# The set-up of a two-layer decoder trunk: new order, finer waits, and part of it moved into the first stages

## The edit

- GpSimd makes the identity first, then the row of angular rates and the constants, and only then issues transfers: the gains of the second layer, the forget bias and the sinks. The sinks come as rows (`sink_row`), and VectorE copies them into the strided `head_sink`.
- ScalarE issues the positions, the gains of the first layer and the compression offsets, ahead of its first copy. Each group has a semaphore of its own; before, all shared `s_rows` and the first transposition and the first cast waited for the whole of it.
- TensorE runs the product of the angles, then the transpositions of x, then those of the gains. It waits for x alone (`s_in` 16), not for x and the memory.
- The memory is loaded after the first weights. Its squares are taken by ScalarE in the first pre-norm, its scaling, transpositions and copies in the `nsa` units 0 to 3 (`memory_scaled`, `memory_turns`, `memory_turned`; ScalarE in place of VectorE, two chunks in one bank). Buffers are laid out anew so that these tiles live on.
- The reduction of the angles goes through VectorE two steps after each chunk of the first pre-norm, and ScalarE takes cos and sin after its last chunk.

```diff
@@ sync
-            sp.dma_start(mem_in[:, :, :], ...).then_inc(s_in, 16)      # second transfer of all
+                if l == 0:                                               # behind the "misc" weights
+                    sp.dma_start(mem_in[:, :, :], ...).then_inc(s_mem_in, 16)
@@ gpsimd
-                for name, vec in (("mix_pre", mix_norm_pre), ...):
-                    for l in range(L):
-                        pool.dma_start(gain_rows[r:r + n, :], ...).then_inc(s_rows, 16)
-                for h in range(KVH):
-                    pool.dma_start(pe_rows[...], ...).then_inc(s_rows, 16)
-                pool.dma_start(pos_int[:, 0:S], ...).then_inc(s_rows, 16)
-                pool.dma_start(pos_int[:, S:S + NT], ...).then_inc(s_rows, 16)
-                pool.dma_start(f_bias[:, :], ...).then_inc(s_rows, 16)
-                pool.dma_start(head_sink[:, :, 1],
-                               swa_sinks....to_broadcast([P, L * H])).then_inc(s_rows, 16)
+            pool.memset(ident[:, :], 0.0).then_inc(s_clear, 1)
+            pool.wait_ge(s_clear, 1)
+            pool.affine_select(out=ident[:, :], ...).then_inc(s_ident, 1)
...
+            pool.memset(pick[:, :].bitcast(F32), 0.0).then_inc(s_const, 1)
+                for name, vec in GAIN_VECS:
+                    pool.dma_start(gain_rows[r:r + n, :], vec[1]....).then_inc(s_gain_next, 16)
+                pool.dma_start(f_bias[:, :], ...).then_inc(s_sink, 16)
+                pool.dma_start(sink_row[:, :], swa_sinks....to_broadcast([P, L * H])).then_inc(s_sink, 16)
...
-            pool.wait_ge(s_mem, 3 + MT + KT)
-            pool.dma_start(mem_hat, mem_t[:, :, :]).then_inc(s_mem_out, 16)
-            pool.wait_ge(s_mem_out, 16)
+                if l == 0:                                               # behind the first power() of the layer
+                    pool.wait_ge(s_mem, KT // 2)
+                    pool.dma_start(mem_hat, mem_t[:, :, :]).then_inc(s_mem_out, 16)
@@ scalar
+                act.dma_start(pos_int[:, 0:S], ...).then_inc(s_pos, 16)
+                act.dma_start(pos_int[:, S:S + NT], ...).then_inc(s_pos, 16)
+                for name, vec in GAIN_VECS:
+                    act.dma_start(gain_rows[...], vec[0]....).then_inc(s_gain_rows, 16)
+                for h in range(KVH):
+                    act.dma_start(pe_rows[...], ...).then_inc(s_gain_rows, 16)
...
-            act.wait_ge(s_reduced, 1)                                    # cos and sin, ahead of the layers
-                next_unit(l, "misc", 0, 0)
-                act.wait_ge(w_used, unit_at(l, UB["misc"], 0) + 2)
+                act.wait_ge(s_gains, 2)
                 for c in range(KT):
                     gained_chunk(l, "mix_pre", c)
+                    if c == 1:
+                        next_unit(l, "misc", 0, 0)
+                    if l == 0 and c in (3, 4):
+                        memory_square(c - 3)
+                if l == 0:
+                    angle_tables()
                 copy_rows(l, "mix_pre")
                 for k in range(len(NSA_AT)):
                     next_unit(l, "nsa", k, 0)
+                    if l == 0 and k == 0:
+                        memory_scaled(0)
+                        memory_scaled(1)
+                    if l == 0 and k in (2, 3):
+                        memory_turned(2 * k - 4)
+                        memory_turned(2 * k - 3)
@@ tensor
-            pe.wait_ge(s_const, 7)
-            pe.wait_ge(s_rows, 16 * (2 * len(GAINS) + KVH + 4))
-            nc.tensor.transpose(turn[0][:, 0:L * NG], gain_rows[:, :], ...)
-            pe.wait_ge(s_in, 32)
+            pe.wait_ge(s_cast, 1)
+            nc.tensor.matmul(o_acc[1][0:R_END, :], inv_row[:, 0:R_END], pos_row[0:1, 0:S], ...)
+            pe.wait_ge(s_in, 16)
             for c in range(KT):
                 ...                                                      # transpositions of x
-            pe.wait_ge(s_mem, 3 + MT)
-            for c in range(KT):
-                ...                                                      # transpositions of the memory
+            nc.tensor.transpose(RBC[:, 0:L * NG], gain_rows[:, :], ...)
+            nc.tensor.transpose(RBC[:, P:P + L * 2 * CMP_LEN], pe_rows[:, :], ...)
...
                         whole_unit(l, "nsa", k, 0, gained_rhs)
+                    if l == 0 and k in (1, 2):
+                        memory_turns(2 * k - 2)
@@ vector
-            ...                                                          # memory: squares, scaling, copies; angles
                     for c in range(KT):
                         gained_rest(l, "mix_pre", c)
+                        for _ in range(2):
+                            next(angles, None)                           # one step of the reduction
+                        if c == 6:
+                            dve.wait_ge(s_mem_square, MT)
+                            nc.vector.tensor_scalar(mem_ms[:, 1, :], mem_ms[:, 0, :], 1.0 / D, EPS, ...)
```

More of the change, by code:

```diff
@@ L299, in build @@
         o_acc = [ctx.enter_context(nc.psum_tensor(f"o_acc{k}", [P, S], F32)) for k in range(2)]
+        with ExitStack() as memory:
+            mem_t = sb("mem_t", [P, KT, M], F32, memory)
+            sb("mem_gap", [P, 2, NT, BW], F32, memory)
+            mem_in = sb("mem_in", [P, MT, D], F32, memory)
         with ExitStack() as st:
@@ L318, in build @@
                 pos_row = sb("pos_row", [P, S + NT], F32, setup)
-                inv_row = sb("inv_row", [1, R_END], F32, setup)
+                inv_row = sb("inv_row", [1, P], F32, setup)
+                sink_row = sb("sink_row", [P, L * H], F32, setup)
+                sb("setup_gap", [P, 8 * S - 3 * P - 2 * (S + NT) - L * H], F32, setup)
                 ang = sb("ang", [R_END, 3, S], F32, setup)
@@ L432, in build @@
         s_const = sem("s_const")
+        s_clear = sem("s_clear")
+        s_ident = sem("s_ident")
         s_in = sem("s_in")
-        s_rows = sem("s_rows")
+        s_mem_in = sem("s_mem_in")
+        s_gain_rows = sem("s_gain_rows")
+        s_gain_next = sem("s_gain_next")
+        s_pos = sem("s_pos")
+        s_sink = sem("s_sink")
+        s_cast = sem("s_cast")
+        s_gain_turned = sem("s_gain_turned")
+        s_gains = sem("s_gains")
         s_dve = sem("s_dve")
@@ L444, in build @@
         s_mem_rstd = sem("s_mem_rstd")
+        s_mem_square = sem("s_mem_square")
+        s_mem_mean = sem("s_mem_mean")
+        s_mem_scaled = sem("s_mem_scaled")
         s_mem_turned = sem("s_mem_turned")
@@ L526, in build @@
         FF_UNITS = [8, 8, FK - 16]
+        GAIN_VECS = [("mix_pre", mix_norm_pre), ("mix_post", mix_norm_post), ("xa_pre", xa_norm_pre),
+                     ("mem", xa_mem_norm), ("xa_post", xa_norm_post), ("ffn_pre", ffn_norm_pre),
+                     ("ffn_post", ffn_norm_post), ("mlaq", mla_q_norm), ("mlakv", mla_kv_norm)]
         block = ctx.enter_context(nc.Block())
@@ L566, in _ @@
                         sp.dma_start(s3[:, :, to:to + ROT // 2], w_in_v[l, :, :, c:c + ROT // 2]).then_inc(misc_raw, 16)
+                if l == 0:
+                    sp.dma_start(mem_in[:, :, :], mem[0].rearrange("(t p) d -> p t d", p=P)).then_inc(s_mem_in, 16)
                 def w_cols(view, name, c0):
@@ L631, in _ @@
             pool.memset(w_f32[:, 0, :], 0.0).then_inc(s_slot, 1)
[L633 to L637, removed]
-                    for l in range(L):
-                        r = l * NG + GB[name]
-                        pool.dma_start(gain_rows[r:r + n, :], vec[l].rearrange("(k p) -> k p", p=P)).then_inc(s_rows, 16)
-                for h in range(KVH):
[L642 to L646, removed]
-                pool.dma_start(head_sink[:, :, 1],
[L648 to L651, removed]
+            pool.memset(ident[:, :], 0.0).then_inc(s_clear, 1)
+            pool.wait_ge(s_clear, 1)
+            pool.affine_select(out=ident[:, :], in_=ident[:, :], compare_op=ALU.not_equal, fill=1.0, base=0,
+                               pattern=[[-1, P]], channel_multiplier=1).then_inc(s_ident, 1)
             pool.memset(inv_row[:, 0:R_R], 0.0)
@@ L657, in _ @@
             pool.memset(ones[:, :], 1.0)
+            pool.memset(pick[:, :].bitcast(F32), 0.0).then_inc(s_const, 1)
+            with nc.allow_non_contiguous_dma(reason="small inputs"):
+                for name, vec in GAIN_VECS:
+                    n = vec.shape[1] // P
+                    r = NG + GB[name]
+                    pool.dma_start(gain_rows[r:r + n, :], vec[1].rearrange("(k p) -> k p", p=P)).then_inc(s_gain_next, 16)
+                pool.dma_start(f_bias[:, :], fox_f_bias.rearrange("l h -> h l")).then_inc(s_sink, 16)
+                pool.dma_start(sink_row[:, :],
+                               swa_sinks.rearrange("(o l) h -> o (l h)", o=1).to_broadcast([P, L * H])).then_inc(s_sink, 16)
+            pool.memset(mask[:, :], 0.0).then_inc(s_clear, 1)
+            pool.memset(row_sees[:, :], 1.0).then_inc(s_clear, 1)
```

(154 more changed lines are left out.)

3 lines of the change are left out of this document (removed).

## The computation

```python
def rmsnorm(x, g):
    y = xf * lax.rsqrt(jnp.mean(xf * xf, axis=-1, keepdims=True) + NORM_EPS)
    return (y * g.astype(jnp.float32)).astype(x.dtype)
...
for l in range(DEPTH):                                  # 2
    h = rmsnorm(x, mix_norm_pre[l])                     # x: (1, 512, 1024)
    (nq, nkc, ..., ff) = split_columns(h @ w_in[l])
    # nsa_mixer, banded_attention(..., swa_sinks[l]), mla_mixer(..., rope(., pos)), fox_mixer
    merged = sum(jax.nn.sigmoid(h @ w_gate[l, i]) * (y @ w_branch[l, i]) for i, y in enumerate(branches))
    x = x + rmsnorm(merged @ w_out[l], mix_norm_post[l])
    hx = rmsnorm(x, xa_norm_pre[l])                     # mem: (1, 256, 1024)
    y = memory_cross_attention(hx, rmsnorm(mem, xa_mem_norm[l]), xa_w_q[l], xa_w_kv[l], xa_w_o[l])
    ...
```

## The kernel as it stood

| what | value |
| --- | --- |
| median of 3 runs | 2662.3 us (2659.16 to 2665.31) |
| profiled execution: its own time, its span | 2658.14 us, 2656.4 us |
| TensorE busy | 2468.6 us (93%) |
| VectorE, ScalarE, GpSimd busy | 1511.3 us, 1129.1 us, 113.7 us |
| TensorE busy in 0 to 20, 20 to 40, 40 to 60, 60 to 80, 80 to 100 us | 0.00, 3.97, 8.87, 9.05, 17.87 us |
| granted clock of TensorE in the same stretches | 1.00, 1.00, 0.81, 0.50, 0.92 |

### Profiler output for the unedited kernel

The page is one execution under the profiler, slowest core; times in us unless marked ns, Lnnn a source line. Parts: engine busy times, 40 slices in busy tenths (PEclk is TensorE's granted clock), DMA queues, the critical chain, the costliest instruction groups (busy, mean ns, idle before and its releaser), DMA issues.

```text
span 2656.4 us, 38023 instructions
## 1 busy us (share of the span) xinstructions
PE 2468.6 (93%) x13452; PEld 2044.0 (77%) x13452; DVE 1511.3 (57%) x3252; ACT 1129.1 (43%) x2257; POOL 113.7 (4%) x191
## 2 busy tenths in 40 slices
PE   1899999899999899999999998989999998999998
PEld 1788777688787778888878876867878786888886
DVE  3557867574475645553246687756727646555423
ACT  1435646463464542222233564636436445322222
POOL 3000000000001010000010000000000011000000
PEclk8899999899999889999989999989999998999999
DMA  4222112213214103333322201222231321233332
GB/s 83 72 78 75 33 58 71 56 49 81 70 49 134 57 25 95 97 100 89 96 69 79 92 28 52 63 54 63 65 87 49 111 87 33 71 95 95 98 92 71
DMA packets 343362, 193.98 MB, mean 73 GB/s; under 512 B 29276, under 2 KB 338640, under 8 KB 342576
## 3 DMA queue, kind: packets, MB, share of 16 engines
q1 hardware_dynamic: 340512, 178.02, 23.4%
q0 software_dynamic: 2704, 14.03, 2.1%
HBM read 184.69 MB, written 7.34 MB: 72 GB/s over the span
## 4 chain that ended last, share of the span: by engine, by line
PE 81%; DVE 8%; issue 4%; ACT 4%; DMA 2%; POOL 1%; DVEq 0%; POOLq 0%; ACTq 0%; SPq 0%
PE acc L1162 64%; PE o_acc L1162 5%; PE turn L1331 3%; PE scores L1162 3%; PE scores L1218 2%; ACT w_hi L757 1%; DVE ring L1895 1%; DVE w_lo L1637 1%; PE scores L1316 1%; DVE p_lo L1736 1%; DMA head_sink<-in_swa_sinks_dram 1%; PE o_acc L1240 1%; PE scores L1233 1%; PE scores L1317 1%; PE scores L1376 1%
## 5 line engine op out<-in xcount | busy, mean ns | idle before, releaser
L1637 DVE TENSOR_TENSOR w_lo<-w_f,w_hi 128x1024 fp32r<-128x1024 f32 x336 | 411.6, 1225 | 562.7 <-ACT w_hi L757 562.4
L1162 PE MATMUL acc<-h_hi,w_hi 128*128 128x512 f32 x1712 | 682.5, 399 | 10.8 <-DVE h_lo L1677 4.8
L1162 PE MATMUL acc<-h_lo,w_hi 128*128 128x512 f32 x1712 | 675.5, 395 | 0.0
L1162 PE MATMUL acc<-h_hi,w_lo 128*128 128x512 f32 x1712 | 675.4, 394 | 0.0
L757 ACT ACTIVATE w_hi<-w_f 128x1024 fp32r<-128x1024 f32 x336 | 353.6, 1053 | 265.8 <-PE acc L1162 255.3
L1162 PEld LDWEIGHTS acc<-h_hi,w_hi 128*128 128x128 f32 x1712 | 325.4, 190 | 73.3 <-issue 8.5
L1162 PEld LDWEIGHTS acc<-h_hi,w_lo 128*128 128x128 f32 x1712 | 325.3, 190 | 67.8
L1162 PEld LDWEIGHTS acc<-h_lo,w_hi 128*128 128x128 f32 x1712 | 325.5, 190 | 59.7
L810 ACT ACTIVATE p_hi<-turn 128x128 fp32r<-128x128 f32 (+3 forms) x356 | 149.6, 420 | 272.5 <-PE turn L1331 271.5
L1736 DVE TENSOR_TENSOR p_lo<-turn,p_hi 128x128 fp32r<-128x128 f32 (+3 forms) x356 | 165.8, 466 | 74.5 <-ACT p_hi L810 73.3
L898 ACT ACTIVATE ring<-ring,neg_max 128x128 f32<-128x128 f32 (+2 forms) x352 | 188.8, 536 | 38.6 <-DVE neg_max L1895 37.8
(11 more groups left out here) (313 smaller groups left out, 3759.1 us busy)
## 6 DMA issues: line engine op xcount, KB each, us to landing
w_f<-in_ffn_w_in_dram SPq DMA_DIRECT2D x88, 512.0 KB, 3.8
w_f<-in_w_gate_dram SPq DMA_DIRECT2D x64, 512.0 KB, 3.9
w_f<-in_w_in_dram SPq DMA_DIRECT2D x62, 512.0 KB, 3.8
w_f<-in_w_branch_dram SPq DMA_DIRECT2D x32, 512.0 KB, 3.5
w_f<-in_ffn_w_out_dram SPq DMA_DIRECT2D x32, 512.0 KB, 4.1
w_f<-in_w_out_dram SPq DMA_DIRECT2D x16, 512.0 KB, 4.1
w_f<-in_ffn_w_out_dram SPq DMA_DIRECT2D x16, 384.0 KB, 3.3
x_spill<-trunk POOLq DMA_DIRECT2D x2, 2048.0 KB, 7.7
```

Source lines behind the costliest of these rows:

```text
L1162: ins = nc.tensor.matmul(dst, a, b, start=(n == 0 and not added), stop=(n == count - 1))
L1637: nc.vector.tensor_tensor(w_lo[:, u % 2, :], w_f32[:, u % 2, :], w_hi[:, u % 2, :].bitcast(F32), ALU.subtract).then_inc(w_ready, 1)
```

## Timing with the edit

Run time went down by 1.6%.

The kernel after takes 2618.73 us (median of 4 runs, 2618.02 to 2622.67); the kernel before 2660.73 us (median of 4, 2658.99 to 2665.31). The ratio is 0.9838, with a 95% interval of 0.9819 to 0.9856: 42 us, or 1.6%, faster; the interval stands for 38 to 48 us.

What follows compares the result with a forecast made beforehand. The prediction took a serial set-up chain, not TensorE, as the bound where the change acts: 50.3 us saved, less 4.5 for the memory's transpositions and 1 for slips, 2662.3 - 45 = 2617 us, 8 times in 10 between 2609 and 2629.

Steps and rivals of the forecast that it cites:

- The set-up is a serial chain: Before the first pre-norm: shared wait until 35.9 us for the sinks (transfer 21.76 us), then x, memory, angles; pre-norm at 70.95 us.
- x lands at 8.9 us: Set-up after the change: x issued at about 0.8 us lands 8.1 us later, positions there by then; pre-norm starts near 20.6 us.
- The 3.3 us: Just ahead of the first pre-norm: gains, first weight split and first chunk take 3.3 us, the same as before.
- 4.5 us come back for the memory's transpositions: Between the units of a stage bounded by TensorE: the memory's transpositions now stand there and cost 4.5 us of TensorE.
- 1 us of slips: First pre-norm: squares and angle steps fit mostly into idle time of ScalarE and VectorE; slips cost 1 us.
- The sum: Whole kernel: 50.3 us saved at the start, less 4.5 and 1, about 45 us; from 2662.3 to 2617 us.
- The way to the slower side: Set-up: thirteen ScalarE issues stall 5.66 us each, pre-norm near 84 us, kernel about 2681 us; slower by over 0.2%: 0.02.

## Looking back

### Why the prediction held, and which of its terms were off

The kernel is 42 us faster because the first pre-norm, from which TensorE is nearly always busy, starts 46.3 us earlier (24.67 us instead of 70.95), and 4.3 us of that are given back by the end of the first stage behind it. Three parts make up the gain, each the difference of two measured kernels at the same mark, the end of the first layer's last `nsa` unit (163.93 us before, 121.98 after), taken in this order:

| step from kernel to kernel | start of the pre-norm | mark | gain at the mark |
| --- | --- | --- | --- |
| before | 70.95 us | 163.93 us | |
| before, with the sinks alone loaded as rows | 54.87 us | 147.45 us | 16.5 us |
| after, with memory and angles alone put back in front | 44.78 us | 137.38 us | 10.1 us |
| after | 24.67 us | 121.98 us | 15.4 us |

The sum is 41.95 us, and the timed medians differ by 42.0. (The marks are of one profile each; by the medians the three steps are 17.5, 12.4 and 15.8 us, together 45.6 and not 42.0, because the first starts from 2664.37 us, which the kernel before took when it was timed anew, and the last ends at a kernel that was timed beside 2660.73.) The first part is the strided transfer of the sinks, the last piece of one shared wait. The third is the memory and the angles, taken out of the serial chain. The second is what else the change does: identity first, transfers in another order on two queues, each waited for alone, one weight split ahead of the first chunk and not two. No run divides it; by the two chains of waits the transpositions of x end 7.1 us earlier (at 21.36 us, not at 28.42), the memory's scaling follows them 2.2 us sooner, and the single weight split saves 0.9 us.

In one place the set-up of the kernel before was not the chain that the prediction had. From 40.30 to 50.04 us the chain went through the distances of positions, on VectorE and then on GpSimd, which only then turned to the norm of the memory; the transpositions of x ran beside them and were done at 44.99 us:

```profile
48.94 1.10 POOL dist_swa L691 x3
50.04 0.70 POOL mem_ms L695
```

Point by point:

- *The set-up is a serial chain: the sinks' transfer, then x, the memory and the angles, one after the other.* Right for the sinks, the memory and the angles. The sinks alone as rows took the kernel from 2664.37 to 2646.83 us; memory and angles alone put back made the kernel after 15.8 us slower (2634.48 us). But x was not in that chain, as shown above: the distances of positions stood in its place.
- *x lands at 8.9 us, the positions by then, and the pre-norm starts at about 20.6 us.* The mechanism was right, the size was off by 4.1 us: the start was 24.67. x took 10.8 us to land, not 8.1 (10.7 to 10.9 in the four kernels with the new order of transfers, 8.1 and 8.3 in the two with the old; which transfer beside it does this was not tried), and the column of positions, 2 KB, took 10.7 us and landed at 12.0. So the product of the angles started at 12.99 us, not at 8.9, which is the whole 4.1 us. The rest of the term, 11.7 us from there to the pre-norm, came out as summed (24.67 - 12.99 = 11.68), in part by luck: product and transpositions took 8.8 us, not 8.4, and from there to the pre-norm it was 2.85 us, not 3.3. The 3.3 us, from 67.67 to 70.95 us, had been misread too: they hold two weight splits and no gains, where the kernel after has the gains and one split. With the product of the angles put behind the transpositions, these started at 11.67 us, when x landed, and the pre-norm at 21.32.
- *4.5 us come back for the memory's transpositions.* Too high. TensorE's chain spends 0.87 us on each of the two groups, 1.74 us in all. In the 4.5 us of before VectorE's copies stood between the transpositions in the chain (three of 0.44 us), and the clock was lower (0.61).
- *1 us of slips, as the squares and the angle steps fit into idle time.* They fit: the first three chunks of the pre-norm take 11.9 us, as before. But the pre-norm is 2.0 us longer (28.07 us against 26.08), for another reason: TensorE's clock stays at the 1.2 GHz level for one chunk more, 4.70 us against 2.70. Beyond the first two `nsa` units, up to the mark, a further 1.7 us goes the same way: the granted clock is 0.79 from 101.5 to 118 us after and 0.89 from 145 to 160 us before, over nearly the same work. The moved work alone does not lengthen these stretches: the kernel with the sinks strided but waited for late has all of it in the same places, and there the pre-norm took 26.27 us, and the way from its start to the mark 93.64 us, not 97.31.
- *The sum, 50.3 - 4.5 - 1 = 45 us, 2617 us.* Measured 42.0 us, 2618.73. Against the sum the start cost 4.1 us more, the memory 2.8 us less, the slips 1 us less, and the clock 2.5 us more (2.0 and 1.7 lost, 1.2 won back in the first two `nsa` units, where 14.20 us at 0.78 became 14.74 at 0.88 although 1.74 us of transpositions came in). Together that is 2.8 us. The forecast is off by 1.7 us only, and that is luck in part: its errors partly cancel, and it was counted from 2662.3 us, 1.6 above the 2660.73 of the kernel before in the end.
- *The way to the slower side, thirteen issues of ScalarE at 5.66 us each.* It did not come: they took 0.27 to 0.66 us each, and all were issued by 6.3 us. SyncE's narrow issue took 5.97 us, much as before.

What the prediction did not see is a coupling in the change. With the sinks put back strided but waited for late, the kernel took 2626.74 us, 8.0 more than after (7.3 at the mark): issued at 9.2 us they hold up the first weight unit, where before, issued at 14.1 us behind it, they only held the shared wait. To wait for the sinks only where they are used was not enough by itself; the rows were needed too.

### What to carry to other kernels

Give each early transfer a semaphore of its own, and then ask of each slow one not only who waits for it but whose bytes come behind it: 8 KB written strided cost 16.5 us through a shared wait, and 7.3 us at the same mark with nobody waiting. Load such a small table as rows and spread it on chip. Work moved off a serial chain into idle slots of other engines earned three quarters of its length here (15.4 of 20.1 us). Of the 4.7 us lost, 3.7 go with TensorE's clock (from the start of the pre-norm to the mark it was 97.31 us, and 93.64 in a kernel with the same work in the same slots), so look for losses there as well as in the slots.

### What the runs showed of the hardware

A shorter idle before the first pre-norm went with a longer pre-norm. In the six traces, in us, between the same two rows of the chain of waits, with TensorE's idle time just before:

| kernel | idle before | pre-norm |
| --- | --- | --- |
| before | 14.22 | 26.08 |
| before, sinks as rows | 14.23 | 25.78 |
| after, memory and angles in front | 13.46 | 25.83 |
| after, strided sinks | 14.74 | 26.27 |
| after | 2.64 | 28.07 |
| after, angles behind x | 1.61 | 27.90 |

In the kernel after the clock is granted in full until 24.0 us, through transpositions that keep TensorE busy and 2 us of idle, and falls to 0.58 in the half microsecond before the pre-norm's first sums, then 0.50 until about 41 us. Before, it had already fallen to 0.50 at 50 to 54 us, in the idle time ahead of the memory's transpositions; it was at 0.90 at 56 to 60 us, fell again at about 59.2 us, 12 us ahead of the pre-norm, and rose at 83.1. So in the kernel after the stretch at 0.50 is the shorter one, 17 us (24.1 to 41.1) against 24, but 16.5 us of it lie in the pre-norm and not 12. Why the level returns when it does is not settled by these runs.

The same clock goes with how long the later norms take, in either kernel. From the inverse norms of the cross-attention's output to those of the next pre-norm it took 29.91 us in layer 1 and 25.08 us in layer 2 before, and 24.44 and 29.88 us after. The windows over these stretches, first before, then after (granted clock in the third column from the end):

```profile
959.00:990.00 31.00, 29.67 (x138) 25.21 (x138) 16.42 (x29) 10.05 (x16) 1.57 (x2) 0.78 0.06 18
...
2244.00:2270.00 26.00, 25.74 (x136) 22.25 (x137) 16.31 (x28) 10.06 (x16) 1.09 (x2) 0.87 0.07 21
```

```profile
918.00:943.00 25.00, 24.11 (x135) 20.76 (x134) 16.15 (x27) 10.06 (x16) 1.57 (x2) 0.93 0.08 22
...
2204.00:2235.00 31.00, 29.64 (x138) 25.18 (x139) 16.40 (x28) 10.05 (x16) 1.65 (x2) 0.78 0.06 17
```

Same work, five microseconds apart, and the two kernels change places between the layers. Single profiles differ by some microseconds behind the mark (2656.4 - 163.93 = 2492.5 us before, 2620.9 - 121.98 = 2498.9 us after). The two norms shown nearly cancel (54.99 us against 54.32); other stretches with norms add to that difference, the largest of them from 872.60 to 902.94 us before, 30.34 us, and from 828.34 to 863.15 us after, 34.81 us, where the granted clock was 0.94 and 0.80. Small effects of the set-up were therefore read at the mark and not from the end of one run.
